# Weighted expert rows added into a row sum in memory by an indirect accumulating DMA, in place of expert rows stored by slot and gathered before the last norm

**Profile.** One profiled execution on the slowest core, in us unless ns is written; L12 is line 12 of the kernel. 1 busy time (PEld: TensorE's weight loads), 2 busy tenths in 40 slices (PEclk: granted clock), 3 DMA queues, 4 the chain that ended last, 5 costly groups with the idle time before them and its releaser, 6 DMA issues.

```text
span 968.7 us, 12752 instructions
## 1 busy us (share of the span) xinstructions
PE 855.7 (88%) x4305; PEld 722.2 (75%) x4306; DVE 609.1 (63%) x733; ACT 448.0 (46%) x514; POOL 213.0 (22%) x226
## 2 busy tenths in 40 slices
PE   5999999998699994199999999999999999999172
PEld 5999999987588873177777778877887887878020
DVE  4089999944675556578788861188314328461498
ACT  4122223545422226058888772288425448462632
POOL 3223564650000000211121111011111111111683
PEclk9999999999799997589999999999999999999595
DMA  8211111114262213369999992179713619936752
GB/s 269 50 44 43 43 44 43 43 45 185 99 236 91 87 49 136 109 242 379 388 390 379 394 390 80 65 296 376 281 43 118 271 43 351 403 139 240 263 203 92
DMA packets 60544, 180.32 MB, mean 186 GB/s; under 512 B 5509, under 2 KB 23942, under 8 KB 56310
## 3 DMA queue, kind: packets, MB, share of 16 engines
q1 hardware_dynamic: 50054, 142.87, 39.8%
q0 software_dynamic: 10464, 37.13, 10.5%
HBM read 157.11 MB, written 26.53 MB: 190 GB/s over the span
## 4 chain that ended last, share of the span: by engine, by line
PE 51%; DVE 10%; issue 7%; ACT 4%; DMA 2%; POOL 1%; ACTq 0%; DVEq 0%; POOLq 0%
PE PS L1509 25%; PE PS L1525 11%; PE PS L1447 10%; ACT BIG L902 3%; PE PS L1294 3%; DVE BIG L320 2%; DVE C L1077 1%; PE PS L1423 1%; DVE RAW L1269 1%; DMA F<-x_rows,MIX 1%; DVE RAW L1261 1%; DVE RAW L1275 1%; DVE TH L1237 1%; DVE F L1233 1%; DMA MIX<-expert_rows,MIX 1%
## 5 line engine op out<-in xcount | busy, mean ns | idle before, releaser
L1509 PE MATMUL PS<-BIG,TH 128*128 128x512 f32 x1248 | 297.4, 394 | 1.5 <-DVE TH L1223 1.5
L1509 PEld LDWEIGHTS PS<-BIG,TH 128*128 128x128 f32 x1248 | 234.4, 190 | 50.3 <-issue 1.9
L1315 PE MATMUL PS<-BIG,WD 128*128 128x352 f32 x1224 | 204.2, 327 | 2.5 <-DVE BIG L1012 2.5
L1315 PEld LDWEIGHTS PS<-BIG,WD 128*128 128x128 f32 x1224 | 199.8, 190 | 4.2 <-DVE BIG L1012 2.6
L1525 PE MATMUL PS<-WD,TH 128*128 128x512 f32 x624 | 160.4, 402 | 10.9 <-DVE TH L1237 10.9
L320 DVE TENSOR_TENSOR BIG<-RAW,BIG 128x2048 fp32r<-128x2048 f32 x64 | 145.0, 2286 | 20.7 <-ACT BIG L902 20.7
L1525 PEld LDWEIGHTS PS<-WD,TH 128*128 128x128 f32 x624 | 112.5, 189 | 38.3 <-DVE BIG L320 17.3
L902 ACT ACTIVATE BIG<-RAW 128x2048 fp32r<-128x2048 f32 x64 | 118.8, 1905 | 7.9 <-PE PS L1447 7.9
L288 DVE SCALAR_TENSOR_TENSOR PS<-RAW,C,PS 128x512 f32<-128x512 f32 x174 | 115.4, 756 | 0.0
L1447 PE MATMUL PS<-BIG,WD 128*128 128x512 f32 (+1 forms) x432 | 102.0, 396 | 11.0 <-DVE BIG L379 11.0
L1447 PEld LDWEIGHTS PS<-BIG,WD 128*128 128x128 f32 (+1 forms) x432 | 78.0, 182 | 31.9 <-issue 11.2
(11 more groups left out here) (196 smaller groups left out, 765.6 us busy)
## 6 DMA issues: line engine op xcount, KB each, us to landing
RAW<-in_w_gate SPq DMA_DIRECT2D x64, 512.0 KB, 6.1
RAW<-in_w_up SPq DMA_DIRECT2D x64, 512.0 KB, 8.1
MIX<-in_w_down SPq DMA_DIRECT2D x32, 1024.0 KB, 8.7
expert_rows<-F POOLq DMA_DIRECT2D x26, 512.0 KB, 7.7
F<-in_w_in SPq DMA_DIRECT2D x17, 512.0 KB, 4.1
F<-in_x_prompt SPq DMA_DIRECT2D x10, 512.0 KB, 4.7
RAW<-in_w_out SPq DMA_DIRECT2D x4, 1024.0 KB, 6.1
x_rows<-F SPq DMA_DIRECT2D x8, 512.0 KB, 3.4
```

The source lines that it names most:

```text
L1315: mm = pe.matmul(bank(3 * q + g, GRP), win[:, q, ws, c, :], xT[:, xs_, c, g * GRP:(g + 1) * GRP], start=(c == 0 and ws + xs_ == 0), stop=( ...
L1509: mm = pe.matmul(bank(h), xe[:, xs_, c, :], w, start=(c == 0 and xs_ + ws == 0), stop=(c == KD - 1 and xs_ == 1))
```

**Starting point.**

| | us |
|---|---|
| median of 3 runs (lowest, highest) | 970.05 (969.63, 971.15) |
| the profiled execution's own time | 970.43 |
| its span, first to last instruction | 968.7 |
| PE busy | 855.7 (88%) |
| DVE busy | 609.1 (63%) |
| ACT busy | 448.0 (46%) |
| POOL busy | 213.0 (22%) |

**Reference program.**

```
x1  = LN1(alpha * x + Mixer(x))               # alpha = 2 ** 0.25
g   = argmax over 4 groups of (x1 @ w_rg + b_rg);  g_p = its softmax probability
top_v, top_i = top_k(logits of group g's 4 experts, 2)
top_w = softmax(top_v) * g_p
moe = sum over the two chosen experts e of top_w[e] * ((silu(x1 @ w_gate[e]) * (x1 @ w_up[e])) @ w_down[e])
out = LN2(alpha * x1 + moe)                   # eps = 1e-5, then * ln2_g + ln2_b
```

**Change tried.** Three things are done in another way.

**Rows are summed in memory.** Beside `x1_dram` there is `acc_dram` (`sum_rows`), 1056 rows and 128 padding rows. SP stores each x1 tile to both, and once the padding rows. In a tile of the expert loop ACT's copy of the result (L957 of the new kernel) multiplies each partition's row by its slot's weight (`gates`, a column per slot tile), and POOL adds the 128 rows into `acc_dram` at their tokens by an indirect DMA with `compute_op=ALU.add`. Empty slots point at the padding rows (the table now gives row 1056 + p for them). A scatter is issued only when the one before has landed.

**The weights are brought to slots.** DVE makes three bf16 parts of the weights, three products with the one-hot (`otw`), PE sums them (18 matmuls of 128x105 into bank 7) and DVE adds the three parts to `gates`. The weights are divided by alpha, and the last norm uses eps / alpha^2, since LN(alpha * a) with eps equals LN(a) with eps / alpha^2.

**The tail** loads the finished sums (9 loads, issued when the last scatter has landed) and norms them: `stats` on the loaded rows, ACT writes the normalized rows to PSUM (`normed`), DVE multiplies PSUM by ln2_g into SBUF, POOL adds ln2_b for tiles 0 to 6 and DVE for 7 and 8. -mean/std is a `tensor_scalar` with rstd as a per-partition scalar. The loads of ln2_g and ln2_b come ahead of the others. The 18 gathers, x1's load and alpha product, the weighting on DVE and PE, the diagonals and the fill of unused slots are gone.

```diff
@@ SP
                 sp.dma_start(x1_dram[i * P:i * P + M, :], trow[(i + 2) % 3][0:M]).then_inc(S("x1_stored"), 16)
+                sp.dma_start(acc_dram[i * P:i * P + M, :], trow[(i + 2) % 3][0:M]).then_inc(S("sum_stored"), 16)
+                if i == 0:
+                    sp.dma_start(x1_dram[TOK:TOK + P, :], trow[2]).then_inc(S("pad_stored"), 16)
+                    sp.dma_start(acc_dram[TOK:TOK + P, :], trow[2]).then_inc(S("pad_stored"), 16)
+                    sp.wait_ge(S("pad_stored"), 32)
                 if i + 3 < NT:
                     sp.wait_ge(S("x1_stored"), 16 * (i + 1))
+                    sp.wait_ge(S("sum_stored"), 16 * (i + 1))
...
-            with sp.Fori(last + 1, YT) as t:
-                sp.dma_start(y_dram[ds(t * P, P), :], x1_dram[0:P, :]).then_inc(S("rest_filled"), 16)
...
+            sp.wait_ge(S("sums_ready"), 1)
             for i in range(NT):
                 M = rows_of(i)
-                sp.dma_start(x1c[i][0:M], x1_dram[i * P:i * P + M, :]).then_inc(S(f"x1_back{i}"), 16)
+                sp.dma_start(x1c[i][0:M], acc_dram[i * P:i * P + M, :]).then_inc(S(f"x1_back{i}"), 16)
@@ POOL
             def tile(t, e, last):
                 pool.wait_ge(S("xe_turned"), t + 2)
                 gather(t + 2)
+                pool.wait_ge(S("y_stored"), 16 * t + 16)
+                pool.tensor_copy(scat, table[:, ds(t, 1)]).then_inc(S("scatter_index"), 1)
+                pool.wait_ge(S("scatter_index"), t + 1)
                 pool.wait_ge(S("y_copied"), t + 2)
-                pool.dma_start(y_dram[ds(t * P, P), :], yrow).then_inc(S("y_stored"), 16)
+                pool.tensor_tensor(carrier[:, 3:4], epsc, epsc, ALU.add)
+                pool.indirect_dma_start(acc_dram, bass.IndirectOffsetOnAxis(ap=scat, axis=0), yrow, None,
+                                        compute_op=ALU.add).then_inc(S("y_stored"), 16)
                 pool.wait_ge(S("rows_in"), 16 * t + 48)
                 index(t + 3)
...
             pool.wait_ge(S("y_stored"), 16 * last + 32)
-            pool.tensor_tensor(carrier[:, 2:3], epsc, epsc, ALU.add)
...
-            for i in range(4):
-                gather_y(i)
+            pool.tensor_tensor(carrier[:, 2:3], epsc, epsc, ALU.add).then_inc(S("sums_ready"), 1)
@@ ACT
-                act.activation(yrow, PS[:, 5:7, :].rearrange("p b n -> p (b n)"), ACT.Copy).then_inc(S("y_copied"), 1)
+                act.wait_ge(S("gates_ready"), 1)
+                act.activation(yrow, PS[:, 5:7, :].rearrange("p b n -> p (b n)"), ACT.Copy,
+                               scale=gates[:, ds(t, 1)]).then_inc(S("y_copied"), 1)
...
+                act.activation(normed(i), x1c[i][0:M], ACT.Identity, bias=nmr[i % 2][0:M],
+                               scale=rstd[i % 2][0:M]).then_inc(S("out_normed"), 1)
@@ DVE
+            do(dve.tensor_scalar(slf, rlf, -1.0, tokid[:, NT:], ALU.mult, ALU.add))
...
-            do(dve.tensor_scalar(oht[:, :, :, 1, :], ohe, tokid[:, NT:], None, ALU.mult))
+            do(dve.tensor_tensor(oht[:, :, :, 1, :], ohe, slf.rearrange("p k (i m) -> p k i m", m=1).to_broadcast(four),
+                                 ALU.mult))
...
+            do(dve.tensor_copy(part[0], wgt))
+            do(dve.tensor_tensor(wrem[0], wgt, part[0], ALU.subtract))
+            do(dve.tensor_copy(part[1], wrem[0]))
+            do(dve.tensor_tensor(part[2], wrem[0], part[1], ALU.subtract))
+            for h in range(3):
+                dve.tensor_tensor(otw[:, :, :, h, :], ohe,
+                                  part[h].rearrange("p k (i m) -> p k i m", m=1).to_broadcast(four), ALU.mult
+                                  ).then_inc(S("gate_hot"), 1)
...
             def finish(i):
                 M = rows_of(i)
                 dve.wait_ge(S("out_normed"), i + 1)
-                dve.tensor_tensor(x1c[i][0:M], x1c[i][0:M], bc_g2[0:M], ALU.mult).then_inc(S("out_scaled"), 1)
+                dve.tensor_tensor(x1c[i][0:M], normed(i), bc_g2[0:M], ALU.mult).then_inc(S("out_scaled"), 1)
             for i in range(NT):
+                q, M = i % 2, rows_of(i)
+                dve.wait_ge(S(f"x1_back{i}"), 16)
+                stats(i, x1c[i][0:M], "2")
+                if i > 0:
+                    finish(i - 1)
+                dve.wait_ge(S("stdev2"), i + 1)
+                dve.reciprocal(rstd[q][0:M], sd[q][0:M]).then_inc(S("norm2"), 1)
+                dve.wait_ge(S("norm2"), 2 * i + 1)
+                dve.tensor_scalar(nmr[q][0:M], mv[q][0:M, 0:1], rstd[q][0:M], -1.0, ALU.mult, ALU.mult
+                                  ).then_inc(S("norm2"), 1)
```

More of the change, by code:

```diff
@@ L218, in build @@
         idxc = mx(1).bitcast(U32)
-        diag = mx(4 * P).rearrange("p (q c m) -> p q c m", q=2, c=2)
+        otw = mx(3 * NT * NTAB).bitcast(BF16).rearrange("p (k i h m) -> p k i h m", k=2, i=NT, h=3)
+        gatep = mx(3 * NTAB)
+        gates = mx(NTAB)
+        padc = mx(1)
+        scat = mx(1).bitcast(U32)
+        epso, warm = mx(1), mx(1)
         carrier = mx(4)
@@ L225, in build @@
         bc_g2, bc_b2 = RAW[:, OFF_BC + D:OFF_BC + 2 * D], RAW[:, OFF_BC + 2 * D:OFF_BC + 3 * D]
-        yg = [MIX[:, i * D:(i + 1) * D] for i in range(4)] + [F2[:, i * TOK:i * TOK + D] for i in range(4)]
         out_a = RAW[:, OFF_STAGE:OFF_STAGE + 3 * WA].rearrange("p (s n) -> p s n", s=3)
@@ L304, in build @@
         N_U, N_C, N_BG = 2 * CA, 2 * CA + CB, 2 * CA + CB + 2 * CC
-        DVE_WEIGHS = 3
-        POOL_SCALES = (1, 4)
-        DVE_SCALES = tuple(i for i in range(NT) if i not in POOL_SCALES)
         def wait_lo(eng, e, u):
@@ L687, in gather_y @@
[L687 removed]
+            pool.tensor_tensor(carrier[:, 2:3], epsc, epsc, ALU.add).then_inc(S("sums_ready"), 1)
+            pool.wait_ge(S("ln2_rows"), 32)
+            for i in range(NT - 2):
                 M = rows_of(i)
[L689 to L696 removed]
@@ L697, in _ @@
[L697 to L710 removed]
+                pool.wait_ge(S("out_scaled"), i + 1)
@@ L1171, in _ @@
             dve.tensor_scalar(NTI[:, NE:2 * NE], inc, -1.0, None, ALU.add).then_inc(S("counts_ready"), 1)
-            dve.tensor_scalar(NTI[:, 2 * NE:], inc[:, NE - 1:], -1.0, float(YT), ALU.mult, ALU.add
-                              ).then_inc(S("counts_ready"), 1)
             ri, rhi, rlo, rlf, tcol, slf = r18
@@ L1205, in _ @@
             do(dve.reciprocal(gp, gsum))
-            do(dve.tensor_scalar(rs, ex, 1.0, None, ALU.add))
+            do(dve.tensor_scalar(rs, ex, ALPHA, ALPHA, ALU.mult, ALU.add))
             do(dve.reciprocal(rs, rs))
@@ L1225, in _ @@
             ins.then_inc(S("xe_lo"), 1)
+            dve.wait_ge(S("gate_sum"), 1)
+            do(dve.tensor_copy(gatep, bank(7, 3 * NTAB)))
+            do(dve.tensor_tensor(gates, gatep[:, 2 * NTAB:], gatep[:, NTAB:2 * NTAB], ALU.add))
+            dve.tensor_tensor(gates, gates, gatep[:, 0:NTAB], ALU.add).then_inc(S("gates_ready"), 1)
             for u in (3, 4, 5):
@@ L1291, in _ @@
+            finish(NT - 1)
+            for i in (NT - 2, NT - 1):
+                M = rows_of(i)
+                dve.wait_ge(S("out_scaled"), i + 1)
+                dve.wait_ge(S("out_ready"), i)
+                dve.tensor_tensor(x1c[i][0:M], x1c[i][0:M], bc_b2[0:M], ALU.add).then_inc(S("out_ready"), 1)
         @block.tensor
@@ L1491, in turn_hid @@
                 mm.then_inc(S("hid_turned"), 1)
+            for c in range(2):
+                for i in range(NT):
+                    M = rows_of(i)
+                    if c + i == 0:
+                        pe.wait_ge(S("gate_hot"), 3)
+                    mm = pe.matmul(bank(7, 3 * NTAB), ohp[0:M, c, i], otw[0:M, c, i].rearrange("p h m -> p (h m)"),
+                                   start=(c + i == 0), stop=(c == 1 and i == NT - 1))
+            mm.then_inc(S("gate_sum"), 1)
             pe.wait_ge(S("rows_in"), 16)
@@ L1535, in _ @@
             expert_tiles(pe, tile)
-            pe.wait_ge(S("tiles_left"), 1)
-            for i in range(DVE_WEIGHS, NT):
-                M = rows_of(i)
-                pe.wait_ge(S("diag_made"), 2 * (i - DVE_WEIGHS + 1))
-                pe.wait_ge(S(f"y_back{i % 4}"), 32 * (i // 4 + 1))
-                if i >= DVE_WEIGHS + 2:
-                    pe.wait_ge(S("out_weighed"), i - 1)
-                for c in range(2):
-                    for h in range(2):
-                        mm = pe.matmul(bank(2 * (i % 2) + h, rows=M), diag[0:M, i % 2, c, 0:M],
-                                       yg[2 * (i % 4) + c][0:M, h * 512:(h + 1) * 512], start=(c == 0), stop=(c == 1))
-                mm.then_inc(S("y_summed"), 1)
 _INS = ["x_prompt", "x_sample", "state_conv_a", "state_pool_b", "state_conv_c", "w_in", "b_in", "conv_a_w",
```

107 lines of the change are left out of this document (26 added, 81 removed).

**Estimate beforehand.** PE carried 51% of the chain of waits, with DMA engines at 0.99 from 434 to 567 us. Tail -24.6, first gather -7.4, tiles +1 and +3 gave -28.0 from 970.43: 942 us, range 935 to 960.

**Effect.** Change in run time: -3.2%.

The new kernel takes 938.41 us in the median of four runs (937.84 to 940.48), the old one 969.86 (969.63 to 971.15) on the same chip: a ratio of 0.9677, with a 95% interval of 0.966 to 0.9694. The forecast was 942 with a range of 935 to 960. The profiled execution of the new kernel took 940.48, with a span of 938.0; it is the slowest of the four, and 1.3 us late already when the routing begins (its last statistics of the first norm start at 369.95, before at 368.67). The profiled executions of kernels that are the same up to there lie between 367.85 and 369.95, so this is the execution's own. Over the output projection nothing was lost: DVE takes 100.5 us from 268.18 to 368.67 before and from 269.45 to 369.95 now, so the doubled stores of x1 cost nothing.

A forecast was written before the change was run, and what follows sets the result against it.

The forecast's parts named there:

- Landing to first statistics: Tail: scatter starts at 897.4, lands in 6 us, then fence and 3.3 us load; DVE begins at 907.1.
- Nine row tiles: Tail: DVE at 3.2 us a tile, 33.9 us from 907.1 to the last add's end at 941.0.
- The 1-element operation: Tail: the new tensor_scalar isn't held by POOL's add, costing 0.16 us; rival held, 14.7 us more, 957, chance 0.15.
- The first gather: End of routing: gather issued 3.1 us earlier, ahead of the weight loads; PE starts at 404.8, 7.4 us won.
- The tiles: Expert loop: 1 us lost to ACT's scaled copy and 3 us to the scatter's transfers.
- The scale: Expert loop: ACT's copy with a per-partition scale, 0 to 0.2 us in each of 15 tiles with weights; 1 us taken.
- The accumulate's traffic: Expert loop: 0.52 MB more read a tile, 0.5 to 1.35 us more per loaded tile; 3 us taken.
- the slack: Expert loop: 5 us by which a weight load may be late before it is felt.
- the late scatter: Expert loop: scatters landing beyond 16.1 us after issue hold ACT's next copy; at 18 us, 989; chance 0.06.
- the dear accumulation: Expert loop: accumulation costs the DMA engines 17 us more, giving 959; chance 0.12.
- the effect on the first gather: End of routing: rival that this side effect doesn't come, weights still standing ahead; 4 to 7 us more, about 948; chance 0.07.
- tail: After ACT's last copy of a tile result: 47.4 us in place of 72.0, 24.6 us won.

The follow-up runs named there:

- experiment 1: New kernel with the tail's -mean/std as a scalar_tensor_tensor with two tensor operands in place of the tensor_scalar: 951.02 us.
- experiments 1 and 2: The first: new kernel, tail's -mean/std as scalar_tensor_tensor, 951.02 us; the second: old kernel, tail's -mean/std as the new kernel's tensor_scalar, 964.9 us.
- experiments 3 and 4: New kernel with two weight subtractions put back directly behind the table, 945.2 us; old kernel with them waiting for POOL's fence, 966.43, or the gather's issue, 961.4.
- experiment 4: Old kernel with DVE's two weight subtractions waiting until POOL's fence ahead of the first gather, 966.43 us, or until the gather's issue, 961.4 us.
- b2_gap: Old kernel with DVE's two weight subtractions waiting only until POOL's fence ahead of the first gather has ended: 966.43 us.
- the second scatter: New kernel with a second accumulating scatter of each tile into a sum nothing reads, ACT's next copy waiting for both: 954.17 us.

**Why the prediction held, step by step.**

- **Landing to first statistics: 1.1 short.** From the last copy's end to the first statistics I had 10.4 us, measured are 11.5. The scatter starts 1.17 behind the copy's end and not 0.7, lands in 6.3 (I chose 6 between 2.9 and 14.5), and the load takes 3.75 (3.3). No row showed an adding scatter, so that the 6 came out so near is in part luck.
- **Nine row tiles: 4.0 too many.** The term was 33.9 and is 29.9 (905.75 to 935.69). I summed durations and gaps, 3.2 us a tile, but starts of the timeline overlap: the product has 1.17 and the next step starts 1.09 behind it. Distances from start to start give 2.84. Seven such tiles make 2.5 of the 4.0. Another 1.0 is the first tile, which takes 2.22 and has no product ahead of it: the sum has ten products for nine tiles. The end behind the last add is 2.3 and not 3.1: before, POOL's closing drain ended last (968.51, behind the last landing of 967.51), and now the last store does.
- **The 1-element operation: right**, and its price of 2.1 a tile too (2.12 in experiment 1), but for six tiles and not seven. The reason I gave (one tensor operand in place of two) is what experiments 1 and 2 varied, together with the instruction. By the Trainium skill, VectorE: DVE Perf Modes, section "Mode 2×_2P — use both read ports for one tensor", read strictly, it would have been held; the 0.21 us beside an add of 2.35 decide against that reading for a single element.
- **The first gather: right in size, 6.9 for 7.4.** The hold by the subtractions is shown from both sides (experiments 3 and 4). What I left out is that the gather's issue (1.36) must fit ahead of them as well; it does so by 0.4 us, for the three products I had counted only as a delay. That it fits is luck: in experiment 4, where it doesn't (`b2_gap`), over half of the gain is gone. The split didn't wait for the subtractions (their end is 404.50, L1217 starts at 404.83): the landing at 403.05 set the start.
- **The tiles: the sum near (2.9 for 4), the split wrong.** The scale was priced at 1 us and costs 2.9, since I took 0 to 0.2 a tile and chose a third, where it is all of 0.19, and since I didn't see the register's share. The accumulate's traffic was priced at 3 and costs 0. The failed step is the limit. 387 and 403 GB/s are what tiles moved whose period ACT set; at 403 my own sum gives nothing behind the slack, at 387 it gives 5.8, and I took 3. The engines carry 417, and the period had 19.15 us. That two wrong terms make a sum near the measured one is luck. The price of a transfer was near: the second scatter costs 21.38 - 18.87 = 2.5 us of a saturated tile, its 1.05 MB at 417 GB/s, so 1.26 for the 0.52 MB that I had at up to 1.35. The rule of the Trainium skill, Collectives: The Full Stack, section "The bandwidth ceiling: the fold count and why AG ≠ RS ≠ AR", that an adding transfer reads two sources, agrees with that number.
- **The rivals:** the late scatter was far off (11.3 at most, and 14.0 with two); the dear accumulation is there only behind a faster ACT, and is 4.9 us there, not 17; the effect on the first gather came.

Against the 942.4 for the profiled execution: -3.7 (tail), +0.5 (gather), -1.1 (tiles), +0.3 (the table's two small rows), +1.3 (late start), and 0.7 more outside the span (940.48 - 938.0, as against 970.43 - 968.7) make 940.4, and it took 940.48. The median of the runs, 938.41, is 3.6 below the forecast.

**What to carry to other kernels.**

A 1-element operation with two SBUF tensor operands waits for the whole of a GpSimd operation beside it, and taking one such hold away helps only as far as the next operation in line has another form (4.6 us where it has two SBUF operands, 12.6 where it reads PSUM). The other way round, put small GpSimd work on a critical path, descriptors of an indirect DMA included, ahead of long two-operand VectorE operations. A transfer's cost in a loop is zero until the engine chain ahead of it is mended, so price it against the limit the DMA engines reach under load, and ask what it will cost the next improvement.
